# Grouped experts: the pass for slots beyond 128 is prepared in the overflow branch instead of in the last group

**Profiler page.** One profiled execution on the slowest core, in us unless ns is written; L12 is line 12 of the kernel. 1 busy time (PEld: TensorE's weight loads), 2 busy tenths in 40 slices (PEclk: granted clock), 3 DMA queues, 4 the chain that ended last, 5 costly groups with the idle time before them and its releaser, 6 DMA issues.

```text
span 1150.2 us, 14467 instructions
## 1 busy us (share of the span) xinstructions
PE 1086.5 (94%) x5518; PEld 912.1 (79%) x5518; DVE 899.5 (78%) x830; ACT 688.6 (60%) x593; POOL 215.8 (19%) x124
## 2 busy tenths in 40 slices
PE   2799999899999999999989999999999999999997
PEld 2797886687788888888878887988778888888885
DVE  6888574557989989899855687585789898998987
ACT  3644455444767767677646453444567676776764
POOL 0875443220000000001002377541000000000100
PEclk9999999899999999999989999999999999999999
DMA  9957788481889989899845656656359898998991
GB/s 385 368 214 300 314 313 325 166 335 46 336 328 350 395 314 401 328 350 399 329 151 205 268 226 251 257 205 269 149 189 362 315 383 345 352 383 319 372 388 40
DMA packets 48286, 337.07 MB, mean 293 GB/s; under 512 B 5466, under 2 KB 5722, under 8 KB 8544
## 3 DMA queue, kind: packets, MB, share of 16 engines
q1 hardware_dynamic: 46784, 331.48, 74.2%
q0 software_dynamic: 576, 1.60, 0.7%
q10 hardware_dynamic: 864, 3.15, 0.7%
HBM read 332.51 MB, written 4.19 MB: 293 GB/s over the span
## 4 chain that ended last, share of the span: by engine, by line
PE 77%; DVE 10%; ACT 5%; issue 3%; POOL 2%; DMA 1%; SPq 0%; DVEq 0%; ACTq 0%; POOLq 0%
PE ps L593 28%; PE ps L399 20%; PE ps L615 11%; PE ps L421 8%; DVE w_low L286 4%; PE ps L528 3%; ACT w_high L280 2%; DMA ring<-stream_dram 1%; PE ps L494 1%; PE ps L602 1%; POOL ada_acc L1037 1%; DVE ada_acc L1124 1%; POOL area L1048 1%; DVE area L1124 1%; PE ps L731 1%
## 5 line engine op out<-in xcount | busy, mean ns | idle before, releaser
L286 DVE TENSOR_TENSOR w_low<-ring,w_high 128x2048 fp32r<-128x2048 f32 x262 | 611.5, 2345 | 125.2 <-ACT w_high L280 124.0
L280 ACT CAST w_high<-ring 128x2048 fp32r<-128x2048 f32 x262 | 499.9, 1912 | 212.5 <-PE ps L399 63.8
L1037 POOL TENSOR_TENSOR ada_acc<-ada_acc,ring 128x1024 f32<-128x1024 f32 x40 | 115.2, 2881 | 283.3 <-DVE ada_acc L1124 144.0
L593 PE MATMUL ps<-w_high,h_high 128*128 128x512 f32 x512 | 160.5, 395 | 3.9 <-DVE h_low L1448 2.4
L593 PE MATMUL ps<-w_low,h_high 128*128 128x512 f32 x512 | 158.0, 390 | 0.0
L593 PE MATMUL ps<-w_high,h_low 128*128 128x512 f32 x512 | 157.9, 389 | 0.0
L1081 POOL DMA_INDIRECT x<-y_kept_dram,back_i x4 | 10.1, 2520 | 547.5 <-DMA y_kept_dram<-scratch 546.9
L593 PEld LDWEIGHTS ps<-w_high,h_low 128*128 128x128 f32 x512 | 96.1, 188 | 20.4
L593 PEld LDWEIGHTS ps<-w_low,h_high 128*128 128x128 f32 x512 | 96.1, 188 | 20.3
L593 PEld LDWEIGHTS ps<-w_high,h_high 128*128 128x128 f32 x512 | 93.8, 188 | 23.0 <-DVE h_low L1448 2.7
L421 PE MATMUL ps<-h_high,w_high 128*128 128x256 f32 x320 | 91.3, 285 | 3.7 <-ACT area L790 3.7
(11 more groups left out here) (203 smaller groups left out, 1463.6 us busy)
## 6 DMA issues: line engine op xcount, KB each, us to landing
ring<-stream_dram SPq DMA_DIRECT2D x310, 1024.0 KB, 6.8
y_kept_dram<-scratch ACTq DMA_DIRECT2D x6, 512.0 KB, 8.4
rows<-gate_bias_dram SPq DMA_DIRECT2D x4, 512.0 KB, 8.6
x<-x_dram SPq DMA_DIRECT2D x1, 1024.0 KB, 7.0
out_dram<-xn SPq DMA_DIRECT2D x2, 512.0 KB, 3.7
area<-decay_dist_dram SPq DMA_DIRECT2D x1, 512.0 KB, 13.5
rows<-final_g_dram SPq DMA_DIRECT2D x1, 512.0 KB, 5.2
const<-const_dram SPq DMA_DIRECT2D x1, 384.0 KB, 12.7
```

The costliest lines, as they stand in the source:

```text
L280: act.copy(w_high[:, m % SPLIT], ring[:, n % RING]).then_inc(high_ready, 1)
L286: dve.tensor_tensor(w_low[:, m % SPLIT], ring[:, n % RING], w_high[:, m % SPLIT].bitcast(F32), ALU.subtract).then_inc(low_ready, 1)
L593: last = pe.matmul(ps[:, 2 * (e % 2) + h, :], a[:, k, 0:P], w[:, m % SPLIT, kc, h * 512:(h + 1) * 512], start=(k == 0 and i == 0), stop=(k ...
L1037: pool.tensor_tensor(acc, acc, ring[:, ADA_OF[job, kp] % RING, 1, :], ALU.add).then_inc(ada_pool, 1)
```

**Old kernel.**

| | us |
|---|---|
| median of 3 runs | 1147.04 |
| lowest, highest | 1146.93, 1147.46 |
| profiled execution, its own time | 1151.94 |
| its span in the trace | 1150.2 |
| TensorE matmuls busy | 1086.5 (94%) |
| VectorE busy | 899.5 (78%) |
| ScalarE busy | 688.6 (60%) |

**Reference program.**

```python
def _grouped_moe(h, router_w, router_b, w_gate_up, w_down):
    t = h.reshape(bsz * seq, d)
    scores = jax.nn.sigmoid((t @ router_w).astype(jnp.float32))
    biased = scores + router_b.astype(jnp.float32)
    grp_top = lax.top_k(biased.reshape(-1, N_GROUPS, EXPERTS_PER_GROUP), TOP_K)[0]
    grp_sel = jnp.argmax(jnp.sum(grp_top, axis=-1), axis=-1)
    in_grp = (jnp.arange(N_EXPERTS) // EXPERTS_PER_GROUP)[None, :] == grp_sel[:, None]
    _, top_idx = lax.top_k(jnp.where(in_grp, biased, -jnp.inf), TOP_K)
    sel = jnp.take_along_axis(scores, top_idx, axis=-1)
    w = sel / jnp.sum(sel, axis=-1, keepdims=True)
    gates = jnp.sum(jax.nn.one_hot(top_idx, N_EXPERTS, dtype=jnp.float32) * w[..., None], axis=1)
    y = jnp.zeros_like(t)
    for e in range(N_EXPERTS):
        gu = t @ w_gate_up[e]
        hid = jax.nn.silu(gu[:, :D_EXPERT]) * gu[:, D_EXPERT:]
        y = y + gates[:, e:e + 1] * (hid @ w_down[e])
    return y
```

**Modification.** In the last group the selection, gather, gates, modulation and split for the fifth "group" are left out. The first four are done at the start of the overflow branch instead, with semaphores of their own, on the same buffers and banks; the split into high and low isn't made there, since the branch multiplies with the plain `gathered`. In the last group VectorE no longer waits for the transposes of `sel`, since it doesn't write `sel` there any more. The counts of the semaphores that go up once or twice per group change from five to four groups per layer.

```diff
--- before.py
+++ after.py
@@ -257,7 +257,8 @@
         y_copied, y_stored, back_known = sem("y_copied"), sem("y_stored"), sem("back_known")
         scattered, x_added, banks_free = sem("scattered"), sem("x_added"), sem("banks_free")
         ov = [{n: sem(f"over{layer}_{n}") for n in ("w", "used", "silu", "hid", "turned", "t_act", "y_high", "y_low", "sel_turned",
-                                                    "sel_t", "scattered", "term", "term_added")} for layer in range(2)]
+                                                    "sel_t", "scattered", "term", "term_added", "sel", "gather", "gates",
+                                                    "in_act", "in_dve", "gates_taken")} for layer in range(2)]
         out_ready, stored = sem("out_ready"), sem("stored")
 
         block = ctx.enter_context(nc.Block())
@@ -520,21 +521,25 @@
             sum_mod(7, 6)
 
 
-            def gather(layer, g, bank):
-
-                pe.wait_ge(sel_ready, g + (5 * layer + 1))
+            def gather_products(bank, done):
+
                 for k in range(KC):
                     for t in range(TT):
                         last = pe.matmul(ps[:, bank if k // 4 else 0, (k % 4) * P:(k % 4 + 1) * P], xn[:, t, k * P:(k + 1) * P], sel[:, t, :],
                                          start=(t == 0), stop=(t == 1))
                     if k % 4 == 3:
-                        last.then_inc(gather_done, 1)
-
-            def gather_gates(layer, g):
+                        last.then_inc(done, 1)
+
+            def gather(layer, g, bank):
+
+                pe.wait_ge(sel_ready, g + (GROUPS * layer + 1))
+                gather_products(bank, gather_done)
+
+            def gather_gates(done):
 
                 for t in range(TT):
                     last = pe.matmul(ps[:, 7, SEQ:SEQ + PER_GROUP], sel[:, t, :], own_gates[:, t, :], start=(t == 0), stop=(t == 1))
-                last.then_inc(gates_done, 1)
+                last.then_inc(done, 1)
 
             def experts(layer):
                 m0 = M_MOE[layer]
@@ -566,7 +571,7 @@
                 def gates_and_count():
 
                     pe.wait_ge(route_ready, layer + 1)
-                    gather_gates(layer, 0)
+                    gather_gates(gates_done)
                     for t in range(TT):
                         last = pe.matmul(ps[:, 6, 0:GROUPS], ones[:, :], rt[:, 1, t * GROUPS:(t + 1) * GROUPS],
                                          start=(t == 0), stop=(t == 1))
@@ -620,9 +625,9 @@
                     for s, (e, kind, j) in enumerate(MOE_ORDER):
                         if kind == "up":
                             if s == 0:
-                                pe.wait_ge(hg_low, g * 2 + (10 * layer + 1))
+                                pe.wait_ge(hg_low, g * 2 + (2 * GROUPS * layer + 1))
                             if s == 2:
-                                pe.wait_ge(hg_low, g * 2 + (10 * layer + 2))
+                                pe.wait_ge(hg_low, g * 2 + (2 * GROUPS * layer + 2))
                             if s == 4 and first:
                                 pe.wait_ge(banks_free, 2 * layer + 1)
                             up(e, j, s)
@@ -640,9 +645,9 @@
                             last.then_inc(sel_turned, 1)
                         elif s in (10, 16, 20):
                             turn_hid({10: 1, 16: 2, 20: 3}[s])
-                        if s == 16:
+                        if s == 16 and not last_group:
                             gather(layer, g + 1, 1)
-                            gather_gates(layer, g + 1)
+                            gather_gates(gates_done)
 
                 group(0, True)
                 with pe.Fori(1, GROUPS - 1) as g:
@@ -660,6 +665,11 @@
                 flag = pe.value_load(over_i[0:1, 0:1], min_val=0, max_val=1)
                 pe.wait_ge(banks_free, 2 * (layer + 1))
                 with pe.If(flag > 0):
+                    pe.wait_ge(o["sel"], 1)
+                    gather_products(1, o["gather"])
+                    gather_gates(o["gates"])
+                    pe.wait_ge(o["in_act"], 1)
+                    pe.wait_ge(o["in_dve"], 1)
                     n_w = 0
                     for e in range(PER_GROUP):
                         for j in range(4):
@@ -883,19 +893,23 @@
                 act.wait_ge(logits_done, layer + 1)
                 act.activation(scratch[0:N_EXPERTS, 0, 0:SEQ], ps[0:N_EXPERTS, 4, 0:SEQ], ACT.Sigmoid).then_inc(scores_by_expert, 1)
 
-                def gathered_up(g):
-
-                    act.wait_ge(gather_done, g * 2 + (10 * layer + 1))
+                def modulate_upper():
+
                     for k in range(4):
                         ins = act.activation(gathered[:, k, :], ps[:, 0, k * P:(k + 1) * P], ACT.Identity,
                                              scale=mod[:, layer, 3, k:k + 1], bias=mod[:, layer, 2, k:k + 1])
-                    ins.then_inc(gathered_act, 1)
+                    return ins
+
+                def gathered_up(g):
+
+                    act.wait_ge(gather_done, g * 2 + (2 * GROUPS * layer + 1))
+                    modulate_upper().then_inc(gathered_act, 1)
 
                 def gathered_high(g):
 
-                    act.wait_ge(gathered_act, g + (5 * layer + 1))
+                    act.wait_ge(gathered_act, g + (GROUPS * layer + 1))
                     act.copy(h_high[:, 0:4, 0:P], gathered[:, 0:4, :]).then_inc(hg_high, 1)
-                    act.wait_ge(gathered_dve, g + (5 * layer + 1))
+                    act.wait_ge(gathered_dve, g + (GROUPS * layer + 1))
                     act.copy(h_high[:, 4:8, 0:P], gathered[:, 4:8, :]).then_inc(hg_high, 1)
 
                 def take_output(g):
@@ -928,9 +942,9 @@
                         if s == 4 and last_group:
                             act.wait_ge(sel_turned, layer + 1)
                             act.copy(sel_t[:, :], ps[:, 7, 0:SEQ]).then_inc(sel_t_s, 1)
-                        if s == 16:
+                        if s == 16 and not last_group:
                             gathered_up(g + 1)
-                        if s == 20:
+                        if s == 20 and not last_group:
                             gathered_high(g + 1)
 
                 gathered_up(0)
@@ -946,6 +960,8 @@
                 flag = act.value_load(over_i[0:1, 0:1], min_val=0, max_val=1)
                 group = act.value_load(over_i[0:1, 1:2], min_val=0, max_val=GROUPS - 1)
                 with act.If(flag > 0):
+                    act.wait_ge(o["gather"], 1)
+                    modulate_upper().then_inc(o["in_act"], 1)
                     n_w = 0
 
                     def load(e, kind, j):
@@ -1417,39 +1433,43 @@
                 m0 = M_MOE[layer]
                 stage = 2 * layer + 1
                 row = GATE_ROW[layer, G2]
-                def choose(g):
+                def choose(g, done):
 
                     for t in range(TT):
                         ins = dve.tensor_scalar(sel[:, t, :], iota, slot_of[:, t, bass.ds(g, 1)], None, ALU.is_equal)
-                    ins.then_inc(sel_ready, 1)
+                    ins.then_inc(done, 1)
 
                 scale_x(stage)
                 store_mod(*((7, 6) if layer == 0 else (11, 4)))
                 h_of(stage, h_all, False)
                 split_low(dve, m0 + LEAD - 1)
                 find_slots(layer)
-                choose(0)
+                choose(0, sel_ready)
                 find_ranks()
                 dve.memset(done_mark[:, 3:4], 0.0).then_inc(banks_free, 1)
 
-                def gathered_down(g, bank):
-
-                    dve.wait_ge(gather_done, g * 2 + (10 * layer + 2))
+                def modulate_lower(bank):
+
                     for k in range(4, 8):
                         ins = dve.tensor_scalar(gathered[:, k, :], ps[:, bank, (k - 4) * P:(k - 3) * P],
                                                 mod[:, layer, 3, k:k + 1], mod[:, layer, 2, k:k + 1], ALU.mult, ALU.add)
-                    ins.then_inc(gathered_dve, 1)
+                    return ins
+
+                def gathered_down(g, bank):
+
+                    dve.wait_ge(gather_done, g * 2 + (2 * GROUPS * layer + 2))
+                    modulate_lower(bank).then_inc(gathered_dve, 1)
 
                 def gathered_low(g, halves=(0, 1)):
 
                     for half in halves:
-                        dve.wait_ge(hg_high, g * 2 + (10 * layer + half + 1))
+                        dve.wait_ge(hg_high, g * 2 + (2 * GROUPS * layer + half + 1))
                         ks = slice(4 * half, 4 * half + 4)
                         dve.tensor_tensor(h_low[:, ks, 0:P], gathered[:, ks, :], h_high[:, ks, 0:P].bitcast(F32), ALU.subtract)\
                            .then_inc(hg_low, 1)
 
                 def take_gates(g):
-                    dve.wait_ge(gates_done, g + (5 * layer + 1))
+                    dve.wait_ge(gates_done, g + (GROUPS * layer + 1))
```

(17 more changed lines are left out.)

**Predicted.** TensorE was taken to set the pace in each layer's last group: 3.9 + 0.8 = 4.7 us earlier, less 0.3, gives 4.4 us per layer, 8.8 for two; 1147.04 - 8.8 = 1138.2 us, range 1136.6 to 1140.2.

**Effect.** The edit saved 0.72% of the run time.

| | before | after |
|---|---|---|
| median, us | 1147.25 (4 runs) | 1140.78 (4 runs) |
| lowest to highest, us | 1146.93 to 1148.84 | 1139.32 to 1141.09 |
| span of the profiled execution, us | 1150.2 | 1138.8 |

The ratio is 0.9928, 95% interval 0.9914 to 0.9942, so the kernel is faster by 0.7% or about 8.3 us (6.7 to 9.9). The medians themselves are 6.5 us apart, just under that interval. 1138.2 us was predicted; the ratio on the 1147.04 us of before gives 1138.8 us, while the median of 1140.78 us lies 0.6 us above the upper end of the stated range.

A forecast was written before the change was run, and what follows sets the result against it.

The forecast's parts named there:

- The products lie on the path: 3.91 us per layer.: Last group of each layer, between two granules: TensorE's gather (3.57 us) and gate products (0.34 us) go, saving 3.91 us.
- The late start of the last granule goes, 0.81 us.: Without ScalarE's casts and the subtracts behind them, split 23 ends in time and TensorE's last granule no longer starts 0.81 us late.
- About 0.3 us are given back behind the last granule.: Behind the last granule's start, release, cast and split take about 4.7 us against 4.35, so 4.7 - 0.3 = 4.4 us per layer.
- TensorE's release of the buffer: After granule 22, about 0.5 us until the buffer is free, ahead of a 1.92 us cast and a 2.29 us split.
- Nothing is given back in the next stage.: After layer 0 the next stage starts on weights already there, so the layer's 4.4 us gain stays whole.
- The strongest way to the other side: Earlier TensorE runs into splits or transfers the gather had hidden, both gains are waited out: 1150 us; slower given 0.01.
- The longer branch costs a little at the jumps.: Part of the slower case (1150 us, slower 0.01): the longer overflow branch bodies cost a little at the jumps.

**Why the prediction was right, and what it left out.**

The main cause of the measured gain is that TensorE no longer makes, in the last group of either layer, the gather and gate products for a fifth selection that nobody reads unless the overflow branch is entered. They take 3.91 us (3.57 + 0.34) on an engine that runs one granule of experts' weights after the other every 2.72 us. With these products alone put back, the stretch from granule 16 of the last group (the granule behind which the products stood) to the scatter, called the tail here, grew from 25.6 to 29.6 us in both layers. ScalarE's and VectorE's part is the rest: 30.0 us with all of it, 29.6 with TensorE's products alone. In two chips' comparisons the whole change gave ratios of 0.9928 (0.9914 to 0.9942) and 0.9919 (0.99 to 0.9938), 8.3 and 9.3 us; the tails give 8.8 us.

That the total follows the tails so closely is in part luck. Two stretches in which the prediction expected no change, from the scatter of layer 0 to the gMLP and from the scatter of layer 1 to the end, came out nearly alike before (17.4 and 14.8 us) and after (16.0 and 14.7, again 16.8 and 14.1). In the other kernels they moved by 2 to 5 us: with the products alone put back the tails were 0.4 us shorter than before in each layer, and the kernel was 3.7 us slower; with the change in one layer alone the tails explain 4.4 us, and the kernels were 6.6 and 6.9 us faster.

Point by point:

- *The products lie on the path: 3.91 us per layer.* Right. 4.0 us per layer with the products alone put back, whether the overflow branch is there or not.
- *The late start of the last granule goes, 0.81 us.* The mechanism was right, the size too large. 0.81 us was the idle time of the weight load, which runs ahead of the matmuls. The matmuls' own rows, the last of granule 22 and the first of granule 23, show less:

```profile
1128.74 0.61 PE L615 MATMUL ps<-w_high,piece_low 128*128 128x512 f32 x2
1129.75 0.74 PE L615 MATMUL ps<-w_high,piece_high 128*128 128x512 f32 x2 [0.39 <-DVE w_low L286]
```

  They start 1.01 us apart, where such rows follow each other every 0.45 to 0.46 us in the granule, so TensorE lost 0.55 us there. From granule 16 the last granule starts after 24.4 us before (1129.75 - 1105.36) and 19.8 us after (1118.41 - 1098.57), 4.55 us earlier in place of 4.7.
- *About 0.3 us are given back behind the last granule.* Direction right, size too large: the last split ended 4.35 us after that granule's start and now ends 4.49 us after it, 0.14 us in place of 0.3. The mis-sized term is TensorE's release of the buffer, put at about 0.5 us: the cast starts 0.25 us after the granule (1118.66 - 1118.41). This error and that of the point above cancel, by luck, and the tail falls by 4.4 us in both layers, as forecast.
- *Nothing is given back in the next stage.* Right. With the change in layer 0 alone, the way from the scatter of layer 0 to the first gather of layer 1 was 259.8 us, against 262.4 before.
- *The strongest way to the other side: splits or transfers hold TensorE up once the gather no longer covers them.* It doesn't happen, but only since the splits' load goes with it. With ScalarE's and VectorE's work alone left in, TensorE waits 0.74 us for the split of granule 19 and starts its last granule late, and a layer saves 3.0 us in place of 4.4.
- *Range of 1136.6 to 1140.2 us.* Too narrow upwards: the median was 1140.78 us. The prediction put the stretches outside the last groups at no difference, and they don't keep their length. Between the scatter of layer 0 and the gMLP, TensorE gets past the overflow branch, which isn't entered, and then waits for nothing that is recorded (2.0 us before, 1.2 and 1.8 us in two traces of the kernel after). In these traces its clock is at the 1.2 GHz level behind that idle time, and the transposes are slow. That stretch took 17.4 us before and 16.0 and 16.8 us in the two traces of the kernel after, 22.2 us with the products alone put back, and 12.7 us in both kernels without the branch. Most of what the executions of one kernel differ by wasn't traced, as only one execution of each was; so how much of the 6.5 us between the medians is such scatter stays open.
- *The longer branch costs a little at the jumps.* Not told apart from the branch as it was. The branch as a whole costs: without it the kernel took 1136.38 us, on the same chip the kernel after 1141.90 us. In their traces the stretch between scatter and gMLP is 4.1 us shorter (12.7 for 16.8) and that behind the second scatter 1.5 us (12.6 for 14.1); with the branch in place and the change in one layer alone that last stretch was 12.8 us too, so its 1.5 us aren't tied to the branch as such.

That TensorE waits there for its own instructions is inferred. One block on instruction queue 8 is transferred in the idle time before these transposes, while the DMA engines are at a share of 0.7 to 1.0, and it is missing there where the branch is missing. The Trainium skill, page "Runtime: NRT & Kernel Launch", section "Instruction fetch mechanics", says that instructions stream in by blocks in sequence and that a taken branch whose target lies outside the current window has to fetch its target first. By that rule, the trace agrees: 1.81 us of wait with the branch, 0.04 us without. Whether the target lay outside the window no trace here shows. The 4.86 us that TensorE waited in straight code, between two transposes, with the products put back, hold a second block on queue 8 (from 587 to 589 us) and went with the branch as well (12.7 us for the stretch); why it stood there and so long isn't shown.

**What to carry to other kernels.**

Work that only a rare branch needs is best made in that branch, and its price on the path is that of the pacing engine's instructions plus what the helpers' work delays; take away both, since the helpers' part that cost 0.4 us beside TensorE's products cost 1.4 us once those were gone. Read a lost time from start to start of the rows of the engine that does the work (1.01 us where 0.45 to 0.46 are usual, so 0.55 us), and not from the idle time of its weight load (0.81 us) or of the matmul row alone (0.39 us). Compare stage lengths in the traces beside the totals: here the tails agreed to 0.1 us between kernels with the same work in them, while totals moved by several us for another reason.

**What the hardware showed that was not expected.**

- Without the overflow branches, which are never entered, the kernel took 5.5 us less of 1142 (1136.38 against 1141.90 us). The traces of before and after show a wait of 1.2 to 2.0 us at the first matmuls behind the one of layer 0, and that with the products put back 1.69 and 4.86 us, with the DMA engines at a share of 0.7 to 1.0.
- Such a wait is mostly paid twice: in six of the seven traces with the branch TensorE's granted clock was 1.00 ahead of its idle time and fell to 0.50 in it or within 1.5 us of its end. Before, 16 transposes took 3.67 us at that level,

```profile
585.72 3.67 PE L386 MATMUL ps<-const,xn 128*128 128x128 f32 x16 [3.60 <-issue]
```

  where the kernel without the branch made them in two runs of 8 with the clock at 1.00:

```profile
578.95 1.06 PE L387 MATMUL ps<-const,xn 128*128 128x128 f32 x8 [0.35 <-DVE xn L1115]
580.22 1.09 PE L387 MATMUL ps<-const,xn 128*128 128x128 f32 x8 [0.20 <-DVE xn L1115]
```

  The exception is the kernel with the change in layer 0 alone: there TensorE was idle for 3.76 us, longer than the 2.77 us of the kernel after in its first trace, the clock stayed at 1.00, and the 16 transposes took 1.97 us. The length of the idle time alone doesn't tell whether the clock falls.

- The time from the end of VectorE's last instruction to the end of the span was 4.4 to 5.3 us in the five traces in which an instruction block on queue 8 was moved in it, and 3.1 us in the four in which none was. That the one causes the other isn't shown.

- With TensorE's products alone put back, of which 36 or 3.9 us of work stand ahead of it in layer 0, the stretch between the scatter of layer 0 and the gMLP was 22.2 us and not 15.7 to 17.4. Small changes of the code ahead of such a place can, it seems, change the total by more than their own work, which the two kernels with the change in one layer alone (6.6 and 6.9 us faster, 4.4 us in the tails) also show.
